# Attention of a hybrid decoder trunk: values matmuls one step later in TensorE's order, four probability buffers, a 40-column gating tile, nine weight slots

## The chip, the cores and the metric

The kernel runs on the 8 cores of one Trainium2 chip, cores 0 to 3 on one die and 4 to 7 on the other. Each core computes one batch element of the input; no data passes between cores. The metric is the device time of the slowest core in microseconds. Each core has TensorE (matmuls, PE in the profile, with weight loads shown as PEld), VectorE (DVE), ScalarE (ACT), GpSimd (POOL, here it only issues weight DMAs) and SyncE (SP, here it only moves x and the output). Each engine runs its own instructions strictly in the order in which the program wrote them, and waits on semaphores for the others.

## The reference, cut to what matters

Two layers, each of a token mixer and a gated MLP, D = 1024, 2048 tokens, 8 heads of 64. The part that the change touches is the attention of the mixer: each query attends to its own block of 256 keys (causal) and to the three earlier blocks with the largest gate, the product of the query and the block's mean key.

```python
for layer in range(DEPTH):
    h = rms_norm(x, norm_mix_g[layer])
    q, k, v, u, gates = jnp.split(h @ w_in[layer], splits, axis=-1)
    y_a = moba_attention(q, k, v) @ w_branch_a[layer]
    y_b = multiscale_pool(u, w_pool[layer], pool_scale[layer]) @ w_branch_b[layer]
    g = sigmoid(gates)
    x = x + (g[:, :, 0] * y_a + g[:, :, 1] * y_b) @ w_out[layer]
    x = x + conv_gated_mlp(rms_norm(x, norm_ffn_g[layer]), ...)
...
# inside moba_attention
gate = jnp.einsum('bhqd,bhnd->bhqn', qc, k_mean)
gate = jnp.where(jnp.arange(nb) < own, gate, NEG_INF)
_, sel = lax.top_k(gate, k_sel)
...
p = jax.nn.softmax(logits, axis=-1)
return (jnp.einsum('bhqnl,bhqnld->bhqd', p_sel, v_g)
        + jnp.einsum('bhql,bhld->bhqd', p_own, v_own))
```

## The kernel before

Everything stays in SBUF between layers. Weights come from HBM as tiles of 128 output columns, converted to bf16 by the DMA, into a ring of `RING` slots; GpSimd issues load i once tile i - RING has been used. The order of the tiles is `load_order`.

One layer is: projections for the first head pair; the attention stage (`mixer`); the gates; the output projection; the MLP in three passes. The attention stage runs over 4 head pairs m, 4 query chunks c of 512, 2 heads h and, within each, steps over pairs of key tiles: 40 steps for a head pair, 160 for a layer (`attention_steps`). A step s has four kinds of work:

- S: scores on TensorE, key tile by query chunk, into two PSUM banks; there are two such slots, s % 2 (banks 0 to 3). Lines L512 and L516 (the causal mask of the diagonal tiles).
- E: one exp on ScalarE from PSUM to `Pt` (L736), into buffer s % 3 of before.
- V: values on TensorE, `Pt` by `Vt`, 65 columns a matmul (the 65th sums the probabilities), into bank 4 or 5 (L532). Eight matmuls in most steps, two in the last one of a chunk and head.
- filler: projections of the next head pair and of the pooling branch, cut in pieces: `Pv` (L472), `Pq`, `Pk`, `Pu` (L465, two matmuls a piece, four pieces a chunk), in banks 6 and 7.

Around them: T, the transpose of the attention output of a chunk (L543), which VectorE then copies to `attnT` (L887); GA, the gate matmul (L580), its ranking on VectorE (Ga, Gb, Gc, the result in `btok`), and GB2 or GB3, the transpose of `btok` (L590), copied to rows 64 to 71 of `qz` (L1000); Umm, the pooling matmul (L570), copied by ScalarE (L759).

When the last piece of a k chunk is done, VectorE copies one head's half (L897), ScalarE the other (L746), and VectorE then reduces the sums of the key blocks (`ksum`, L843). A q chunk is copied in the same way (L892, L741). A u chunk is copied by ScalarE (L754) or later by VectorE (L908).

`attention_order` writes one list of these items, and each engine's program takes from it its own part in that order. So the list sets the order on every engine. In iteration s it holds S(s+1), E(s), the filler pieces due, whatever else is due, and V(s). T is put in the list of things to come for three steps behind the last V of its chunk; of T, Umm, GB2 and GB3 at most one goes in an iteration. Long projections alternate between banks 6 and 7; the short items (T, Umm, GA, GB) take the bank that the current projection does not use.

A bank is handed on by `claim`: the first writer of a bank waits for the one who emptied it last.

```python
def claim(b, *by):

    if b in emptied:
        pe.wait_ge(*emptied[b])
    emptied[b] = by
```

The scores' slot s % 2 is claimed with `("E", l, s)`, T's bank with `("attn", l, m, c)`, a k chunk's with `("k", l, m, c)` (the reduction), a q chunk's with `("q", l, m, c)` (ScalarE's half).

Of the kernel before, what the change touches and what calls it, by code (L numbers as in the profile page):

```python
# [40 lines left out]
CB_ONE = 320  # L41
NCB = 322

RING = 10
BASE = 16512
TOP = 229344
DEEP = {0: 0, 1: 11, 2: 23}
# [60 lines left out]
def attention_order(steps):  # L108
# [49 lines left out]
    def do(t):  # L158
# [12 lines left out]
        if kind == "u" and k == 3:  # L171
# [11 lines left out]
            for k2, (kind2, args) in enumerate(todo):  # L183
                waiting.append((now + 1 + k2 // 2, kind2, False, args))

    plan = m1_plan()
    when = {}
    for m in range(4):
# [7 lines left out]
    for s in range(len(steps)):  # L196
        now = s
        if s % 40 in (11, 23):
            due(gate_parts)
            due("GB2" if s % 40 == 11 else "GB3")  # L200
        if s + 1 < len(steps):
            order.append(("S", s + 1))
        order.append(("E", s))
        if s in when:
            q, left = when[s]
            while q and sum(p[0] for p in q) > left + 0.2:
                do(q.pop(0)[1])
        due()
        m, c, h, first, last, seg = steps[s]
        count["o"] += first  # L210
        order.append(("V", s, 4 + count["o"] % 2))
        if last and h == 1:
            waiting.append((now + 3, "T", True, (m, c)))
    while waiting:
        due(every=True)
    return order
# [27 lines left out]
def program(table, counting):  # L244
# [18 lines left out]
    with ExitStack() as es:  # L263
        top = [BASE]

        def at(name, shape, dt, off):
            return nc.alloc_sbuf_tensor_at(name, shape, dt, offset=off)
# [25 lines left out]
        o = top[0]  # L293
        offs = {}
        for name, n in (("pooled", 16384), ("attn", 16384), ("kz", 16384), ("qz", 8192), ("v", 8320),
                        ("P", 6144), ("atok", 2048), ("u", 4224), ("tA", 2112), ("tB", 2112),
                        ("mx", 1024), ("t16", 64), ("gm", 256), ("cA", 1024), ("cE", 1024),
                        ("rank", 256), ("btok", 2048), ("ksum", 64), ("ksb", 64), ("rec", 32)):
            offs[name] = o
            o += n  # L300
        if o > TOP:
# [3 lines left out]
        kz = at("kz", [128, 2, 2, S_LEN], BF16, offs["kz"])  # L305
        qz = at("qz", [128, 2, S_LEN], BF16, offs["qz"])
        Vt = at("Vt", [128, 2, 16, 2, 65], BF16, offs["v"])
        Pt = at("Pt", [128, 3, 1024], BF16, offs["P"])
        atok = at("atok", [128, 2, 4, 128], BF16, offs["atok"])
        ub = at("ub", [128, 2, 528], F32, offs["u"])  # L310
        tA = at("tA", [128, 528], F32, offs["tA"])
# [4 lines left out]
        cA = at("cA", [128, 8, 8, 8], BF16, offs["cA"])  # L316
        cE = at("cE", [128, 8, 8, 8], BF16, offs["cE"])
        rank = at("rank", [128, 64], F32, offs["rank"])
        btok = at("btok", [128, 2, 4, 128], BF16, offs["btok"])
        ksum = at("ksum", [128, 2, 8], F32, offs["ksum"])  # L320
        ksb = at("ksb", [128, 2, 2, 8], BF16, offs["ksb"])
        rec = at("rec", [128, 2, 4], F32, offs["rec"])
# [63 lines left out]
        def chunk(c):  # L386
            return slice(c * 512, (c + 1) * 512)
# [36 lines left out]
        def tensor_program():  # L424
# [51 lines left out]
            def mixer(l):  # L476
# [16 lines left out]
                for item in order:  # L493
# [25 lines left out]
                    elif kind == "V":  # L519
                        s, ob = item[1:]  # L520
                        m, c, h, first, last, segs = steps[s]
                        st, pi = m % 2, s % 3
                        if first:
                            claim(ob, "atok", l, m, c, h)
                        pe.wait_ge("E", l, s)
# [19 lines left out]
                    elif kind == "Pv":  # L545
                        m, c, k, b = item[1:]
                        w = weights(l, "v", m)
                        if k == 0:
                            claim(b, "v", l, m, c)
                        ins = project_v(w, n, c, b, k, k + 1)  # L550
                        if k == 3:
                            ins.then_inc(pe.sem, pe.mark("Pv", l, m, c))
                            if c == 3:
                                used(l, "v", m)
                    elif kind in ("Pq", "Pk", "Pu"):
                        m, c, k, b = item[1:]
                        w = weights(l, kind[1], m)
                        if k == 0:
                            claim(b, kind[1], l, m, c)
                        ins = project(w, n, c, b, 2 * k, 2 * k + 2)  # L560
                        if k == 3:
                            ins.then_inc(pe.sem, pe.mark(kind, l, m, c))
                            if c == 3:
                                used(l, kind[1], m)
                    elif kind == "Umm":
                        g, c, u, j, b = item[1:]
                        claim(b, "pooled", l, g, c)
                        pe.wait_ge("wpl")
                        pe.wait_ge("Umix", l, g, c)
                        t.matmul(bank(b), wpl[:, l, g, :], mx[:, :], start=True, stop=True).then_inc(  # L570
                            pe.sem, pe.mark("Umm", l, g, c))
                    elif kind == "GA":
                        m, c, b = item[1:]
                        claim(b, "gm", l, m, c)
                        pe.wait_ge("q", l, m, c)
                        pe.wait_ge("ksb", l, m)
                        for j in range(4):
                            for h in range(2):
                                a = (j * 2 + h) * 8
                                ins = t.matmul(bank(b, a, a + 8),  # L580
                                               qz[0:72, h, c * 512 + j * 128:c * 512 + (j + 1) * 128],
                                               ksb[0:72, m % 2, h, :], start=True, stop=True)
                        ins.then_inc(pe.sem, pe.mark("GA", l, m, c))
                    elif kind in ("GB2", "GB3"):
                        m, c, b = item[1:]
                        trb = bank(b).bitcast(BF16)
                        claim(b, "GB", l, m, c)
                        pe.wait_ge("btok", l, m, c)
                        for j in range(4):
                            ins = t.transpose(trb[:, j * 128:(j + 1) * 128], btok[:, c % 2, j, :], ident)  # L590
                        ins.then_inc(pe.sem, pe.mark("GBt", l, m, c))

            def gates(l):
# [104 lines left out]
        def scalar_program():  # L698
# [19 lines left out]
            def mixer(l):  # L718
# [8 lines left out]
                for item in order:  # L727
                    kind = item[0]
                    if kind == "E":
                        s = item[1]  # L730
                        segs = steps[s][5]
                        w, sl, pi = sum(x[2] for x in segs), s % 2, s % 3
                        act.wait_ge("S", l, s)
                        if s >= 3:
                            act.wait_ge("V", l, s - 3)
                        a.activation(Pt[:, pi, 0:w], ps[:, sl * 1024:sl * 1024 + w], AF.Exp, scale=0.125).then_inc(  # L736
                            act.sem, act.mark("E", l, s))
                    elif kind == "Pq" and item[3] == 3:
# [80 lines left out]
        def vector_program():  # L819
# [32 lines left out]
            def mixer(l):  # L852
# [17 lines left out]
                for item in order:  # L870
# [110 lines left out]
                    elif kind == "Gc":  # L981
# [8 lines left out]
                            dve.wait_ge("GBt", l, m - 1, c)  # L990
                        r4 = rank[:, :].rearrange("p (j h n) -> p j h n", j=4, h=2)
                        for h in range(2):
                            v.scalar_tensor_tensor(btok[:, c % 2, :, 64 + 32 * h:72 + 32 * h], r4[:, :, h, :], 3.0, mn,
                                                   ALU.is_ge, ALU.mult).then_inc(dve.sem, dve.mark("btok", l, m, c))
                    elif kind in ("GB2", "GB3"):
                        m, c, b = item[1:]
                        trb = bank(b).bitcast(BF16)
                        dve.wait_ge("GBt", l, m, c)
                        for h in range(2):
                            v.tensor_copy(qz[64:72, h, chunk(c)], trb[64 + 32 * h:72 + 32 * h, 0:512]).then_inc(  # L1000
                                dve.sem, dve.mark("GB", l, m, c))

            def gates(l):
# [189 lines left out]
```

## Time and profile before

| | us |
|---|---|
| median of 3 runs (2144.34 to 2147.32) | 2145.11 |
| the profiled execution, device time | 2146.74 |
| its span, slowest core (core 3) | 2145.7 |
| its span, fastest core (core 5) | 2134.8 |
| TensorE busy in the span | 1904.5 |
| VectorE busy | 1258.6 |
| ScalarE busy | 826.1 |
| first attention stage, about | 84.5 to 360 |
| second attention stage, about | 1118 to 1397 |

The span runs from the first to the last instruction of a core. Busy time of TensorE counts matmuls with modelled ends, so neighbours overlap a little; where the start of one row and the start of the next are subtracted, one gets what the engine took for it. "Idle before" a row, in square brackets in the timeline, is the time in which its engine did nothing, with what ended it.

### The profile page before, as it was taken

The page shows a single profiled execution, that of the slowest core. Times are in us where ns is not written, and L with a number is a line of the kernel's source. Part 1 is how long each engine was busy: PE and PEld are TensorE (multiplying, and loading weights), DVE is VectorE, ACT ScalarE, POOL GpSimd, SP SyncE. Part 2 cuts the span into 40 slices and gives each one's busy share as a digit, 9 for nine tenths or more (in the row PEclk, how much of TensorE's full clock was granted, in tenths as well). Part 3 has the DMA queues.
Part 4 walks back from the last instruction along what each step waited for, and adds up shares of the span by engine and source line. Part 5 has one row for each costly group of instructions (what it writes and reads, how often), then busy time and mean ns, then how long its engine had stood idle before and what let it go on. Part 6 is the DMA issues. An engine that isn't in the chain of part 4 may idle for free.

```text
span 2145.7 us, 31830 instructions; the slowest of 8 cores (2134.8 to 2145.7 us)
## 1 busy us (share of the span) xinstructions
PE 1904.5 (89%) x12288; PEld 945.7 (44%) x12288; DVE 1258.6 (59%) x1720; ACT 826.1 (39%) x995; POOL 125.1 (6%) x240
## 2 busy tenths in 40 slices
PE   1878878999999999999998887899999999999997
PEld 1644534444544444443455554444444434434444
DVE  2643554334678658658773544633456874874876
ACT  3366555222344124224436555622233430430443
POOL 1000000000000000000010000000001000000000
PEclk9999999999999999999999999999999999999998
DMA  9100100222122222222130010021203222213213
GB/s 221 18 14 2 31 11 11 34 41 45 28 40 33 39 35 31 38 40 27 19 57 11 6 26 11 11 35 30 45 15 55 35 33 36 38 27 45 32 18 157
DMA packets 38658, 79.56 MB, mean 37 GB/s; under 512 B 4320, under 2 KB 8544, under 8 KB 38496
## 3 DMA queue, kind: packets, MB, share of 16 engines
q0 software_dynamic: 33760, 60.39, 19.4%
q1 hardware_dynamic: 4752, 17.15, 2.4%
q8 instruction: 101, 1.65, 0.3%
q14 instruction: 45, 0.37, 0.1%
HBM read 129.51 MB, written 8.39 MB: 64 GB/s over the span
## 4 chain that ended last, share of the span: by engine, by line
PE 53%; DVE 23%; issue 12%; ACT 9%; DMA 2%; DVEq 0%; SPq 0%; ACTq 0%; POOL 0%; POOLq 0%
PE ps L465 18%; PE ps L651 13%; DVE tg L1059 10%; DVE tv L1059 6%; ACT tv L795 5%; PE ps L638 5%; PE ps L512 4%; PE ps L532 3%; PE ps L607 3%; PE ps L614 3%; ACT Pt L736 3%; PE ps L472 2%; DMA xs<-xt 2%; DVE hs L838 1%; PE ps L458 1%
## 5 line engine op out<-in xcount | busy, mean ns | idle before, releaser
L465 PE MATMUL ps<-hs,ring 128*128 128x512 bf16 x4608 | 1074.1, 384 | 70.3 <-DVE tv L1059 44.7
L465 PEld LDWEIGHTS ps<-hs,ring 128*128 128x128 bf16 x4608 | 446.0, 99 | 616.5 <-issue 119.3
L651 PE MATMUL ps<-hid,ring 128*128 128x512 bf16 x1408 | 308.8, 380 | 16.7 <-DVE hid L1038 15.1
L736 ACT ACTIVATE Pt<-ps 128x1024 bf16<-128x1024 f32 x320 | 277.6, 895 | 80.9 <-PE ps L512 47.5
L1059 DVE SCALAR_TENSOR_TENSOR tv<-ps,pv,tv 128x1024 f32<-128x1024 f32 (+2 forms) x176 | 225.8, 1283 | 119.0 <-ACT tv L795 109.8
L1059 DVE SCALAR_TENSOR_TENSOR tg<-ps,pv,tg 128x1024 f32<-128x1024 f32 (+2 forms) x176 | 225.0, 1279 | 32.5 <-ACT tg L795 23.4
L651 PEld LDWEIGHTS ps<-hid,ring 128*128 128x128 bf16 x1408 | 136.9, 98 | 183.4 <-issue 23.0
L801 ACT ACTIVATE tg<-tg 128x1024 f32<-128x1024 f32 x88 | 93.1, 1058 | 316.2 <-DVE tg L1059 316.1
L795 ACT ACTIVATE tg<-ps,pv 128x1024 f32<-128x1024 f32 x88 | 106.1, 1205 | 274.4 <-PE ps L465 270.7
L512 PE MATMUL ps<-qz,kz 72*128 72x512 bf16 (+3 forms) x640 | 184.1, 358 | 0.0
L532 PE MATMUL ps<-Vt,Pt 128*128 128x65 bf16 x2176 | 121.4, 196 | 55.9 <-ACT Pt L736 55.7
L532 PEld LDWEIGHTS ps<-Vt,Pt 128*128 128x128 bf16 x2176 | 102.7, 99 | 128.2 <-issue 101.9
L1009 DVE TENSOR_TENSOR s<-s,ps 128x512 f32<-128x512 f32 x64 | 44.0, 687 | 190.4 <-PE ps L607 190.4
L1071 DVE TENSOR_TENSOR xs<-xs,ps 128x512 f32<-128x512 f32 x128 | 87.3, 687 | 107.0 <-PE ps L651 107.0
L715 ACT ACTIVATE sq<-xs 128x512 bf16<-128x512 f32 x128 | 79.1, 630 | 150.1 <-DVE xs L1023 150.0
L1023 DVE TENSOR_TENSOR xs<-xs,ps 128x512 f32<-128x512 f32 x128 | 83.6, 684 | 51.4 <-PE ps L638 34.3
L638 PE MATMUL ps<-mergedT,ring 128*128 128x512 bf16 x512 | 112.8, 379 | 0.0
L1038 DVE TENSOR_TENSOR hid<-tg,tv 128x1024 bf16<-128x1024 f32 x88 | 107.0, 1216 | 0.6
L770 ACT ACTIVATE s<-ps 128x512 f32<-128x512 f32 x64 | 38.3, 598 | 177.3 <-PE ps L465 177.3
L795 ACT ACTIVATE tv<-ps,pv 128x1024 f32<-128x1024 f32 x88 | 104.5, 1188 | 0.0
L838 DVE SCALAR_TENSOR_TENSOR hs<-xs,pv,ps 128x512 bf16<-128x512 f32 x128 | 85.7, 742 | 11.9 <-PE ps L458 11.9
L398 POOL DMA_DIRECT2D ring<-w_in x64 | 34.1, 543 | 813.0 <-PE ps L532 324.2
(82 smaller groups left out, 1303.3 us busy)
## 6 DMA issues: line engine op xcount, KB each, us to landing
ring<-w_up POOLq DMA_DIRECT2D x88, 256.0 KB, 3.8
ring<-w_in POOLq DMA_DIRECT2D x64, 256.0 KB, 4.4
xs<-xt SPq DMA_DIRECT2D x16, 512.0 KB, 28.1
yt<-yst SPq DMA_DIRECT2D x16, 512.0 KB, 2.7
ring<-w_down POOLq DMA_DIRECT2D x32, 224.0 KB, 3.7
ring<-w_ab POOLq DMA_DIRECT2D x16, 256.0 KB, 4.5
ring<-w_out POOLq DMA_DIRECT2D x16, 256.0 KB, 5.2
ring<-w_down POOLq DMA_DIRECT2D x16, 256.0 KB, 3.8
```

Of the source, the lines that this page charges most:

```text
L465: ins = t.matmul(bank(b), w[:, kc, :], hs[:, c, kc, :], start=(kc == 0), stop=(kc == 7))
L512: ins = t.matmul(ps[:, a:a + w], kz[0:72, st, h, kt * 128:(kt + 1) * 128], qz[0:72, h, c * 512 + qo:c * 512 + qo + w], start=True, stop=no ...
L532: ins = t.matmul(bank(ob, j * 128, j * 128 + 65), Pt[:, pi, a:a + 128], Vt[:, st, kt, h, :], start=fresh, stop=(last if j >= 2 else kt == ...
L638: ins = t.matmul(bank(b), w[:, kc, :], mergedT[:, kc, chunk(c)], start=(kc == 0), stop=(kc == 7))
L651: ins = t.matmul(bank(b), w[:, kc, :], hid[:, kc, chunk(c)], start=(kc == 0), stop=(kc == hi - lo - 1))
L736: a.activation(Pt[:, pi, 0:w], ps[:, sl * 1024:sl * 1024 + w], AF.Exp, scale=0.125).then_inc(act.sem, act.mark("E", l, s))
L795: a.activation(t, ps[:, p0:p0 + 1024], AF.Identity, bias=pv[:, pb + PV_CB + col:pb + PV_CB + col + 1], scale=pv[:, pb + PV_CW2 + col:pb + ...
L801: a.activation(t, t, AF.Silu).then_inc(act.sem, act.mark("silu", l, i, hf))
L838: v.scalar_tensor_tensor(out, xs[:, c, kc, :], pv[:, GCOL[n] + kc:GCOL[n] + kc + 1], bank(7), ALU.mult, ALU.mult).then_inc(dve.sem, dve.ma ...
L1038: v.tensor_tensor(hid[:, i - FPASS[[i < 8, i < 15, True].index(True)][0], hf * 1024:(hf + 1) * 1024], tg[:, hf, :], tv[:, hf, :], ALU.mult ...
L1059: v.scalar_tensor_tensor(t[:, lo_t:], ps[:, p0 + lo_t - d:p0 + 1024 - d], pv[:, pb + col0 + col:pb + col0 + col + 1], t[:, lo_t:], ALU.mul ...
L1071: v.tensor_tensor(xs[:, c, m, :], xs[:, c, m, :], bank(DOWN_BANKS[k % 8]), ALU.add).then_inc(dve.sem, dve.mark("dadd", l, p, m, c))
```

## The change

It has four parts. V(s) goes into the list in iteration s+1 instead of s (`values(s - 1)` at the end of the iteration); its T follows three steps behind that. `Pt` gets a fourth buffer, and E(s) waits for V(s-4). `btok` holds 40 columns a tile instead of 128, with the two heads' gates at columns 0 and 32, so its transpose gives 40 rows. The ring has nine slots instead of ten.

```diff
-RING = 10
+RING = 9
...
+    def values(s):
+        m, c, h, first, last, seg = steps[s]
+        count["o"] += first
+        order.append(("V", s, 4 + count["o"] % 2))
+        if last and h == 1:
+            waiting.append((now + 3, "T", True, (m, c)))
...
         due()
-        m, c, h, first, last, seg = steps[s]
-        count["o"] += first
-        order.append(("V", s, 4 + count["o"] % 2))
-        if last and h == 1:
-            waiting.append((now + 3, "T", True, (m, c)))
+        if s > 0:
+            values(s - 1)
+    values(len(steps) - 1)
...
-                        ("P", 6144), ("atok", 2048), ("u", 4224), ("tA", 2112), ("tB", 2112),
+                        ("P", 8192), ("atok", 2048), ("u", 4224), ("tA", 2112), ("tB", 2112),
...
-        Pt = at("Pt", [128, 3, 1024], BF16, offs["P"])
+        Pt = at("Pt", [128, 4, 1024], BF16, offs["P"])
...
-        btok = at("btok", [128, 2, 4, 128], BF16, offs["btok"])
+        btok = at("btok", [128, 2, 4, 40], BF16, offs["btok"])
...
-                        st, pi = m % 2, s % 3
+                        st, pi = m % 2, s % 4
...
-                            ins = t.transpose(trb[:, j * 128:(j + 1) * 128], btok[:, c % 2, j, :], ident)
+                            ins = t.transpose(trb[0:40, j * 128:(j + 1) * 128], btok[:, c % 2, j, :], ident)
...
-                        if s >= 3:
-                            act.wait_ge("V", l, s - 3)
+                        if s >= 4:
+                            act.wait_ge("V", l, s - 4)
...
-                            v.scalar_tensor_tensor(btok[:, c % 2, :, 64 + 32 * h:72 + 32 * h], r4[:, :, h, :], 3.0, mn,
+                            v.scalar_tensor_tensor(btok[:, c % 2, :, 32 * h:32 * h + 8], r4[:, :, h, :], 3.0, mn,
...
-                            v.tensor_copy(qz[64:72, h, chunk(c)], trb[64 + 32 * h:72 + 32 * h, 0:512]).then_inc(
+                            v.tensor_copy(qz[64:72, h, chunk(c)], trb[32 * h:32 * h + 8, 0:512]).then_inc(
```

Lines of the changed kernel are five higher from here on: its scores are L517, its values L537, T is L548, projections L470 and L477, Umm L575.

The first place is on TensorE, layer 0, head pair 1, where the first k chunk of head pair 2 ends (ring_58 is its weight tile). Before:

```order
L465 MATMUL ps<-hs,ring_58 128x512 x4
L532 MATMUL ps<-Vt,Pt 128x65 x8
L512 MATMUL ps<-qz,kz 128x256
L516 MATMUL ps<-cbs 128x128
L465 MATMUL ps<-hs,ring_58 128x512 x4
L532 MATMUL ps<-Vt,Pt 128x65 x8
L512 MATMUL ps<-qz,kz 128x512 x2
```

In the changed kernel, from the same four projection matmuls on:

```order
L470 MATMUL ps<-hs,ring_58 128x512 x4
L548 MATMUL ps<-cbs,atok 128x128 x4
L537 MATMUL ps<-Vt,Pt 128x65 x8
L517 MATMUL ps<-qz,kz 128x256
L521 MATMUL ps<-cbs 128x128
L470 MATMUL ps<-hs,ring_58 128x512 x4
L537 MATMUL ps<-Vt,Pt 128x65 x8
L517 MATMUL ps<-qz,kz 128x512 x2
```

T(1,1) (L548), which stood one iteration ahead of the first row, now stands between the k chunk that ends in the first row and the next one, and the values groups are those of V54 and V55 instead of V55 and V56. T has bank 6, and so has the next k chunk.

On VectorE at the same place, before:

```order
L1000 COPY qz<-ps 8x512 x2
L887 COPY attnT<-ps 128x512
L897 CAST kz<-ps 64x512
L843 TENSOR_REDUCE ksum<-ps 128x2
L877 RECIPROCAL rec<-ps 128x4
```

And in the changed kernel:

```order
L1005 COPY qz<-ps 8x512 x2
L902 CAST kz<-ps 64x512
L848 TENSOR_REDUCE ksum<-ps 128x2
L892 COPY attnT<-ps 128x512
L902 CAST kz<-ps 64x512
```

The copy of T's result has moved behind the half copy and the reduction of the k chunk.

The second place is on TensorE at the start of head pair 1, where the last q chunk (ring_55) ends and the v projection of head pair 2 (ring_57) begins. Before:

```order
L465 MATMUL ps<-hs,ring_55 128x512 x4
L543 MATMUL ps<-cbs,atok 128x128 x4
L532 MATMUL ps<-Vt,Pt 128x65 x8
L512 MATMUL ps<-qz,kz 128x512 x2
L472 MATMUL ps<-ring_57,hs 128x128 x8
L570 MATMUL ps<-mx,wpl 128x512
L532 MATMUL ps<-Vt,Pt 128x65 x2
L512 MATMUL ps<-qz,kz 128x512 x2
L472 MATMUL ps<-ring_57,hs 128x128 x16
L532 MATMUL ps<-Vt,Pt 128x65 x8
```

In the changed kernel:

```order
L470 MATMUL ps<-hs,ring_55 128x512 x4
L537 MATMUL ps<-Vt,Pt 128x65 x2
L517 MATMUL ps<-qz,kz 128x512 x2
L477 MATMUL ps<-ring_57,hs 128x128 x8
L548 MATMUL ps<-cbs,atok 128x128 x4
L537 MATMUL ps<-Vt,Pt 128x65 x8
L517 MATMUL ps<-qz,kz 128x512 x2
L477 MATMUL ps<-ring_57,hs 128x128 x16
L575 MATMUL ps<-mx,wpl 128x512
L537 MATMUL ps<-Vt,Pt 128x65 x2
```

T has moved from ahead of the first v piece (both in bank 7) to behind it, into bank 6; Umm has moved one iteration down.

## Rows read from the trace of the kernel before

**Rows 1.** The cores: span, mean granted TensorE clock.

```profile
core 3: 2145.7 us, clock 0.981
core 5: 2134.8 us, clock 0.985
```

**Rows 2.** Busy time by stage: both attention stages; columns: us, PE, PEld, DVE, ACT, POOL, PEclk, DMA.

```profile
84.50:360.00 275.50, 221.89 (x2419) 132.07 (x2416) 139.62 (x308) 166.06 (x206) 7.39 (x14) 0.96 0.11 16
...
1118.00:1397.00 279.00, 226.73 (x2450) 135.86 (x2448) 140.96 (x310) 166.29 (x207) 7.93 (x15) 0.95 0.11 16
```

**Rows 3.** Waits, whole span: who waits for whom, us in total, times, longest.

```profile
PE ps L532 <- ACT Pt L736: 55.7, 66, 1.5
...
ACT kz L746 <- DVE kz L897: 37.9, 24, 2.3
...
ACT qz L741 <- DVE qz L892: 37.3, 24, 2.8
...
PE ps L580 <- DVE ksb L953: 9.7, 8, 1.6
```

**Rows 4.** Timeline at the first place, all engines: start, us, what, [idle before].

```profile
176.48 1.02 PE L465 MATMUL ps<-hs,ring 128*128 128x512 bf16 x4
...
177.34 0.41 PE L532 MATMUL ps<-Vt,Pt 128*128 128x65 bf16 x8
...
177.75 1.02 PE L465 MATMUL ps<-hs,ring 128*128 128x512 bf16 x4
178.38 0.59 ACT L746 ACTIVATE kz<-ps 64x512 bf16<-64x512 f32 x1 [2.33 <-DVE kz L897]
179.00 1.30 ACT L736 ACTIVATE Pt<-ps 128x1024 bf16<-128x1024 f32 x2
179.08 0.69 DVE L843 TENSOR_REDUCE ksum<-ps 128x2 f32<-128x512 f32 x1 [0.79 <-ACT kz L746]
...
180.17 0.40 PE L532 MATMUL ps<-Vt,Pt 128*128 128x65 bf16 x8 [1.40 <-ACT Pt L736]
...
180.41 0.59 PE L512 MATMUL ps<-qz,kz 72*128 72x512 bf16 x2
```

**Rows 5.** Timeline where the first q chunk of head pair 2 ends.

```profile
195.16 1.03 PE L465 MATMUL ps<-hs,ring 128*128 128x512 bf16 x4
...
196.63 0.59 ACT L741 ACTIVATE qz<-ps 64x512 bf16<-64x512 f32 x1 [1.30 <-DVE qz L892]
197.25 1.02 ACT L736 ACTIVATE Pt<-ps 128x1024 bf16<-128x1024 f32 x1
...
197.48 0.38 PE L543 MATMUL ps<-cbs,atok 128*128 128x128 bf16 x4 [1.30 <-ACT qz L741]
...
199.05 0.60 PE L512 MATMUL ps<-qz,kz 72*128 72x512 bf16 x2
```

**Rows 6.** Timeline at the second place.

```profile
154.51 1.03 PE L465 MATMUL ps<-hs,ring 128*128 128x512 bf16 x4
...
155.38 0.39 PE L543 MATMUL ps<-cbs,atok 128*128 128x128 bf16 x4
...
156.42 0.59 ACT L741 ACTIVATE qz<-ps 64x512 bf16<-64x512 f32 x1 [1.86 <-DVE qz L892]
...
156.81 0.61 PE L472 MATMUL ps<-ring,hs 128*128 128x128 bf16 x8 [0.36 <-DVE attnT L887]
...
159.71 0.38 PE L512 MATMUL ps<-qz,kz 72*128 72x512 bf16 x1
```

**Rows 7.** Timeline of ScalarE at the start: the squares of x pieces 1, 12 and 13 to 16.

```profile
10.20 1.06 ACT L809 ACTIVATE sq<-xs 128x1024 bf16<-128x1024 f32 x1
...
48.84 1.06 ACT L809 ACTIVATE sq<-xs 128x1024 bf16<-128x1024 f32 x1 [4.00 <-DMA xs<-xt]
...
51.29 4.11 ACT L809 ACTIVATE sq<-xs 128x1024 bf16<-128x1024 f32 x4
```

**Rows 8.** The page, parts 5 and 6: output projection and its weight loads.

```profile
L638 PE MATMUL ps<-mergedT,ring 128*128 128x512 bf16 x512 | 112.8, 379 | 0.0
...
ring<-w_out POOLq DMA_DIRECT2D x16, 256.0 KB, 5.2
```

More of the change, by code:

```diff
@@ L295, in program @@
         for name, n in (("pooled", 16384), ("attn", 16384), ("kz", 16384), ("qz", 8192), ("v", 8320),
-                        ("P", 6144), ("atok", 2048), ("u", 4224), ("tA", 2112), ("tB", 2112),
+                        ("P", 8192), ("atok", 2048), ("u", 4224), ("tA", 2112), ("tB", 2112),
                         ("mx", 1024), ("t16", 64), ("gm", 256), ("cA", 1024), ("cE", 1024),
-                        ("rank", 256), ("btok", 2048), ("ksum", 64), ("ksb", 64), ("rec", 32)):
+                        ("rank", 256), ("btok", 640), ("ksum", 64), ("ksb", 64), ("rec", 32)):
             offs[name] = o
@@ L731, in mixer @@
                         segs = steps[s][5]
-                        w, sl, pi = sum(x[2] for x in segs), s % 2, s % 3
+                        w, sl, pi = sum(x[2] for x in segs), s % 2, s % 4
                         act.wait_ge("S", l, s)
-                        if s >= 3:
-                            act.wait_ge("V", l, s - 3)
+                        if s >= 4:
+                            act.wait_ge("V", l, s - 4)
                         a.activation(Pt[:, pi, 0:w], ps[:, sl * 1024:sl * 1024 + w], AF.Exp, scale=0.125).then_inc(
```

## The prediction

> **What bounds the kernel now.** I read four views: the cores, the busy time by stage, the waits, and the timeline at the places where the change moves something.
>
> The slowest core is core 3, with a span of 2145.7 us [rows 1]. In the busy time by stage the reader is to look at TensorE, the first pair of columns. In the two attention stages it is busy 221.9 of 275.5 us and 226.7 of 279.0 us, and ScalarE 166 us of each [rows 2]. So TensorE idles 53.6 and 52.3 us there, 106 us in all, and nobody else is full. Attention is bound by TensorE plus the time in which it waits.
>
> The waits tell for whom [rows 3]. Over half is one kind: the values matmuls (L532) wait 66 times, 55.7 us, for the exp (L736). The exp alone is not slow. In 48 cases ScalarE itself had stood still for a VectorE copy of half a projection (L746, L741: 37.9 and 37.3 us), because the copies of a projected chunk stand in its queue ahead of the next exp.
>
> The timeline shows one such wait [rows 4]. The last two of the four matmuls issued at 176.48 end a k projection. VectorE copies one half, ScalarE copies the other at 178.38, and only then runs the exp, at 179.00. TensorE meanwhile does a values group, scores and four more projection matmuls, and stops for 1.40 us until 180.17. This chain begins at the end of a projection, so it begins earlier if the projection stands earlier in TensorE's queue.
>
> **The change, part by part.**
>
> *Values one step later.* It is tempting to expect all 55.7 us back. But the scores have two PSUM slots, s % 2, and the change leaves them: S(s+3) claims the slot that E(s+1) empties. Before, TensorE stops at V(s+1) with all scores up to s+2, all projection pieces up to step s+1 and all values up to s issued. After, it stops at S(s+3), with exactly the same work issued. The wait moves from the values to the scores, and its end is still that of E(s+1). What is won is smaller: between two such stops the projection that starts the chain stands one values group earlier, so the chain starts earlier by that group. A group of eight takes 0.24 us (180.17 to 180.41 [rows 4]); one of two a quarter, 0.06. Four projection matmuls of 512 columns take 0.86 (176.48 to 177.34), so two of them, or the two of a scores step, 0.43. Every wait for the exp listed is longer than this, or about as long, so each gives its group and not more. In the places that follow, S, E, V and P stand for scores, exp, values and projection pieces of a step.
>
> For one head pair with k and q projections in it (six of the eight: three in each layer) I add up:
>
> - k, first chunk. The transpose T of the attention output moves behind the last k piece. Its copy to attnT moves behind the ksum reduction on VectorE, whose own wait is for ScalarE's half. Behind T, the next k projection claims T's bank 6. The reduction starts 179.08 and takes 0.69, the 0.42 copy follows: bank free about 180.2. Before, TensorE resumed at 180.17 with V, then S at 180.41. After, it resumes about 180.2 with four k matmuls (0.86), V 0.24, and S only at 181.3: 0.9 us later [rows 4]. V57, a group of two, is replaced by V56, one of eight, ahead of the next chain: another 0.18. Together **+1.07**.
> - Two further k waits, two q waits, two u waits: 6 × 0.24 = **-1.44**.
> - q, first chunk. T stood just behind the q projection and waited 1.30 us for the q copies of its bank [rows 5]. After, V65, S68 and a q piece (0.24 + 0.43 + 0.43) stand ahead of T, which then waits 0.2. TensorE reaches its next stop at about 197.85 and is released by the exp, which ends 198.28, 0.14 later as elsewhere; the debt of one group is already off: 198.18 against 199.05. **-0.87**.
> - last chunk. T(.,3) was ahead of a v projection that then waited 0.36 for bank 7 [rows 6]. After, T takes bank 6 one step later and waits for the q copy (ScalarE, 156.42 + 0.59, less 0.24), so it goes at 156.9. V 0.24, S 0.43, two v pieces 0.9, Umm 0.2, V 0.06 follow, and S46 comes at 158.96 instead of 159.71: the wait of V44 for an exp held up by the pooled copy is gone. **-0.75**.
> - first chunk: T one step later no longer waits for the gating copy of bank 7 (0.28, in four of six): **-0.19** on average. This small wait I read from the timeline in the same way.
>
> Sum -2.18 for each of six, **-13.1 us**. In the last head pair of each layer the five waits of the list give 0.2 each: **-2.0**. There T and Umm also swap order and bank at two places. The nearest row is the copy of 0.59 to 0.69 that the next claimant waits for; I bound this by -3 and +3 for all four and take 0.
>
> *Four probability buffers.* E(s) waits for V(s-4) where it waited for V(s-3). V(s-4) is issued ahead of S(s), for which the exp waits anyway. Cost nothing; with three buffers, E(s) would wait for V(s-3), which stands just ahead of S(s) too.
>
> *Gating tile of 40 columns.* The memset at the start shrinks while everything waits for x. The 64 transposes still stream 128 columns; the copies keep their shape. Nothing.
>
> *Nine slots: the start.* Ten weight tiles of 512 KB in HBM are issued in the first 7 us and share the DMA engines with x. ScalarE squares each x piece as it lands: twelve pieces from 10.20 to 48.84, so 3.5 us for a piece. After the weights are in, four more pieces are squared back to back in 4.11 us, so a piece needs at most 1.4 us when it has the engines alone [rows 7]. A weight tile thus costs about 3.5 - 1.4 = 2.1 us. The tenth is now fetched after 81 us, when the engines are idle. The 12th piece, 48.84, starts the chain over statistics and scaling to the first projection, so all moves by **-2.0 us**; bounds are 0 (if the piece lands ahead of the tile all the same) and -3. The Trainium skill (DMA: Bandwidth & Descriptors, opening table) gives about 27 GiB/s for an engine; 512 KB over 16 engines is then an estimate of 1.1 us. By it the sum would be 0.9 us smaller. The rows, which have all cores loading at once, say more, and I go by them.
>
> *Nine slots: later.* No wait of TensorE for a weight tile is among those of the profile. The tightest place is the output projection, which holds eight tiles to its last chunk: the eighth, wo7, is now issued when the gates end and lands 5.2 us later; seven groups of eight matmuls, 112.8 / 64 = 1.76 us each, come first, 12.3 us [rows 8]. Nothing; if that cover were gone it would be 5 us in each layer.
>
> **Sum**: -13.1 - 2.0 - 2.0 = -17.1 us. The profiled execution took 2146.7 us for its span of 2145.7; it comes to 2129.6. It lay 1.6 us above the median of the runs, so I predict 2128.0 us.
>
> **Rivals.**
>
> 1. *The lag gives nothing.* If the chains are not anchored at the projections but at the previous exp, the release comes at the same time and only the start is won: about 2143, within the noise. For it: two score slots. Against: ScalarE idles 2.33 and 1.30 us before its copies [rows 4, 5], so it waits for the projection and not for itself. 8%.
> 2. *All 55.7 us go*: 2145 - 56 - 2 = 2087. It needs TensorE to find other work while the exp is late; with the claims on the scores' slots there is none. 1%.
> 3. *Slower: the moved T.* At the first k chunk its bank hands 1.07 us to the next projection. The change moves all 32 transposes. If every one met its copy behind a waiting reduction or pooled copy, they would cost 34 us against 66 × 0.22 + 2 won: about 2163. It decides from 20 on (then over 2149). Against: at the q and last chunks VectorE is idle behind the q copy, and T's copy goes at once [rows 5, 6]. 4%.
> 4. *The clock comes back too.* The granted clock averages 0.96 and 0.95 in the two attention stages, against 0.981 over the span: some stretches there run at 1.2 instead of 2.4 GHz [rows 1, 2]. Over these stages that is 0.04 × 275.5 + 0.05 × 279 = 25 us of full-speed time. If fewer stops gave half back: 2128 - 12.5, about 2115.5. Against: the stops for the key sums (L580, 9.7 us in eight, up to 1.6 us [rows 3]) stay. The Trainium skill (TensorE: Matmul & The Clock Gate, the part on psum-queue depth-cycling) states that short idles between groups of matmuls that cycle through PSUM banks bring the half clock; that speaks for this rival. 9%.
>
> My forecast has 78%. Its own range is 2121 to 2136: the unknown swaps ±3, the start +2/-1, and ±3 for the slowest core's clock, whose stretches at half rate cost some 1.7 us each and fall as they like. The range to 8 in 10, reaching toward rival 4 and part of rival 1, is 2119 to 2138. A difference under 0.2% (4.3 us) can't be told from none. Faster by more: forecast, rivals 2 and 4, less a tail, 0.87; within: 0.09; slower: 0.04.
>
> **What would show it.** The wait of the values for the exp should nearly vanish, and one of the scores (L517 of the changed kernel) for the exp should stand in its place, some 60 times and about 40 us. At the first k chunk a projection should wait about 1.5 us for attnT, six times. T's wait for the q copy should fall from 1.3 to about 0.2 each, and a new one of about 0.8 appear at the last chunk. The first projection should start near 59.4 instead of 61.4. Each attention stage should be 7 to 8 us shorter, all others as long as before. I am wrong if the new wait plus the old remainder is as long as 55.7 us, or if T waits, or makes others wait, in more places than these.

## The result and the profile after

The changed kernel takes 2131.98 us, the kernel before 2147.32 us in the same series (medians). The ratio is 0.9928, interval [0.9913, 0.9944]: 15.4 us, or 0.7%, faster. The forecast was 2128.0 in a range of 2119 to 2138.

In the profiled execution cores 0 and 1 had a long stretch of lower clock in the first MLP, as cores 2 and 3 had in attention in that of experiment 3, so core 3, the one of [rows 1] to [rows 7], is shown here, and the means of experiment 3 are over the other six cores. The view of the cores:

```profile
core 1: 2144.5 us, clock 0.968
...
core 3: 2121.2 us, clock 0.985
```

For the stages a mean over the eight cores is the steadier number. "Attention" below is the time from the first scores matmul of a layer to its first branch matmul (L607 before, L612 after), read from each core's timeline. Before, the two stages took 280.7 and 279.8 us; after, 271.8 and 273.3. That is 15.4 us for both together (560.5 to 545.1), as large as the whole gain. The first projection starts at 59.1 instead of 60.5, mean of the cores; on core 3 at 58.1 instead of 61.4.

The windows of [rows 2] stop short of the end of the two stages of core 3, at 360 and 1397, where the stages end at 366.7 and 1402.4. Over the whole stages, with the same columns, before:

```profile
84.50:366.70 282.20, 228.54 (x2436) 134.48 (x2434) 139.62 (x308) 168.63 (x209) 7.39 (x14) 0.95 0.10 16
1120.20:1402.40 282.20, 229.75 (x2436) 135.94 (x2434) 139.62 (x308) 168.21 (x209) 7.40 (x14) 0.95 0.10 16
```

And after:

```profile
81.00:350.40 269.40, 224.59 (x2436) 137.32 (x2434) 138.29 (x308) 166.27 (x209) 7.39 (x14) 0.97 0.11 16
1104.90:1377.30 272.40, 225.40 (x2436) 137.89 (x2434) 138.11 (x308) 166.87 (x209) 7.39 (x14) 0.97 0.11 16
```

TensorE's idle time on core 3 went from 53.7 and 52.5 us to 44.8 and 47.0. Its busy time fell too, by 8.3 us in both stages together, at a granted clock of 0.97 instead of 0.95. That second part is of this core: in the mean of the eight, TensorE is busy for 451.1 us of both stages before and 451.3 after, and idles 109.5 and 93.8. What the change wins is idle time.

The waits of TensorE on core 3 after, against [rows 3]:

```profile
PE ps L517 <- ACT Pt L741: 32.8, 45, 1.5
PE ps L470 <- DVE attnT L892: 12.7, 6, 2.1
...
PE ps L585 <- DVE ksb L958: 6.8, 8, 1.3
...
PE ps L548 <- DVE rec L882: 4.1, 3, 1.9
...
PE ps L548 <- DVE cA L984: 3.4, 3, 1.9
```

The 55.7 us in 66 waits of the values are gone, and 32.8 us in 45 waits of the scores (L517) stand in their place. The longest is as long as before. Two new waits have come: six times a projection waits 2.1 us for T's copy, and six times T itself (L548, the last two rows) waits, 7.5 us in all.

The timeline after at the first place, to be read beside [rows 4]:

```profile
170.92 1.02 PE L470 MATMUL ps<-hs,ring 128*128 128x512 bf16 x4
171.78 0.39 PE L548 MATMUL ps<-cbs,atok 128*128 128x128 bf16 x4
...
172.83 0.59 ACT L751 ACTIVATE kz<-ps 64x512 bf16<-64x512 f32 x1 [1.92 <-DVE kz L902]
173.45 1.30 ACT L741 ACTIVATE Pt<-ps 128x1024 bf16<-128x1024 f32 x2
173.53 0.69 DVE L848 TENSOR_REDUCE ksum<-ps 128x2 f32<-128x512 f32 x1 [0.79 <-ACT kz L751]
174.13 0.41 DVE L892 COPY attnT<-ps 128x512 bf16<-128x512 bf16 x1
174.69 1.86 PE L470 MATMUL ps<-hs,ring 128*128 128x512 bf16 x4 [2.11 <-DVE attnT L892]
```

T goes at once, but its copy stands behind the reduction, and the next projection, whose bank T has, behind the copy. TensorE resumes 3.77 us after the projection began; before it was 3.69 (176.48 to 180.17). It has then four projection matmuls ahead of the next scores. Here they took 1.66 us (174.69 to the values at 176.35) and not 0.86. The granted clock is the third column from the end in the view by stretch: full up to the end of the stop, and half, 1.2 GHz, behind it:

```profile
170.92:174.58 3.66, 1.66 (x21) 0.95 (x18) 1.70 (x3) 1.72 (x3) 0.00 (x0) 1.00 0.00 0
174.69:177.90 3.21, 3.21 (x15) 1.43 (x16) 0.00 (x0) 0.06 (x1) 0.00 (x0) 0.50 0.00 0
```

The first q chunk after, against [rows 5], where T had waited 1.30 us:

```profile
193.06 0.59 ACT L746 ACTIVATE qz<-ps 64x512 bf16<-64x512 f32 x1 [1.30 <-DVE qz L897]
...
193.68 1.02 ACT L741 ACTIVATE Pt<-ps 128x1024 bf16<-128x1024 f32 x1
...
193.91 0.27 PE L548 MATMUL ps<-cbs,atok 128*128 128x128 bf16 x2 [0.19 <-ACT qz L746]
```

And the last chunk, against [rows 6]:

```profile
150.51 0.68 PE L517 MATMUL ps<-qz,kz 72*128 72x512 bf16 x2
...
151.03 0.61 PE L477 MATMUL ps<-ring,hs 128*128 128x128 bf16 x8
...
151.47 0.59 ACT L746 ACTIVATE qz<-ps 64x512 bf16<-64x512 f32 x1 [2.84 <-DVE qz L897]
...
152.32 0.38 PE L548 MATMUL ps<-cbs,atok 128*128 128x128 bf16 x4 [0.69 <-DVE cA L984]
```

The v piece (L477) no longer waits, and T waits 0.69 us instead. The view puts this wait down to VectorE's cA, but the kernel lets T wait only for its bank, which ScalarE's q copy empties, and for the attention output, and T goes 0.26 us behind the end of the q copy (152.06), as it does at the q chunk (193.65 and 193.91). The six waits of this kind on core 3 are 0.69, 0.79, 1.10, 1.10, 1.88 and 1.89 us, so this place is the shortest. Where T waits 1.88 us (at 1175.4), VectorE had part of the gate ranking ahead of its half of the q copy.

### The profile page after: what moved, and what is told of

Same layout as the page of the kernel before. It is cut to its first block, busy times and chain, and to the rows that moved or that the text cites. A ratio compares the mean times of both kernels' runs of the same rounds, so it can differ in the third digit from the quotient of the medians.

```text
span 2144.5 us, 31843 instructions; the slowest of 8 cores (2121.2 to 2144.5 us)
## 1 busy us (share of the span) xinstructions
PE 1931.6 (90%) x12288; PEld 960.8 (45%) x12288; DVE 1256.8 (59%) x1720; ACT 823.1 (38%) x995; POOL 125.0 (6%) x240
## 4 chain that ended last, share of the span: by engine, by line
PE 60%; DVE 20%; issue 10%; ACT 7%; DMA 2%; SPq 0%; DVEq 0%; ACTq 0%; POOL 0%; POOLq 0%
PE ps L470 24%; PE ps L656 15%; DVE tg L1064 9%; DVE tv L1064 5%; PE ps L517 5%; PE ps L643 5%; ACT tv L800 4%; PE ps L619 3%; PE ps L612 3%; PE ps L477 2%; PE ps L537 2%; ACT Pt L741 2%; DMA xs<-xt 2%; DVE hs L843 1%; PE ps L463 1%
## 5 line engine op out<-in xcount | busy, mean ns | idle before, releaser
L470 PE MATMUL ps<-hs,ring 128*128 128x512 bf16 x4608 | 1090.2, 388 | 75.9 <-DVE tv L1064 37.8
L470 PEld LDWEIGHTS ps<-hs,ring 128*128 128x128 bf16 x4608 | 450.5, 99 | 635.9 <-issue 188.0
L656 PE MATMUL ps<-hid,ring 128*128 128x512 bf16 x1408 | 321.5, 392 | 14.1 <-DVE hid L1043 14.1
L517 PE MATMUL ps<-qz,kz 72*128 72x512 bf16 (+3 forms) x640 | 183.4, 357 | 33.4 <-ACT Pt L741 32.9
L537 PEld LDWEIGHTS ps<-Vt,Pt 128*128 128x128 bf16 x2176 | 107.9, 100 | 59.9 <-issue 10.1
L537 PE MATMUL ps<-Vt,Pt 128*128 128x65 bf16 x2176 | 122.2, 197 | 1.4 <-ACT Pt L741 1.4
L843 DVE SCALAR_TENSOR_TENSOR hs<-xs,pv,ps 128x512 bf16<-128x512 f32 x128 | 85.7, 742 | 12.5 <-PE ps L463 12.5
L403 POOL DMA_DIRECT2D ring<-w_up x88 | 46.5, 528 | 612.2 <-PE ps L470 288.9
```

Of the source, the lines that this page charges most:

```text
L470: ins = t.matmul(bank(b), w[:, kc, :], hs[:, c, kc, :], start=(kc == 0), stop=(kc == 7))
L517: ins = t.matmul(ps[:, a:a + w], kz[0:72, st, h, kt * 128:(kt + 1) * 128], qz[0:72, h, c * 512 + qo:c * 512 + qo + w], start=True, stop=no ...
L537: ins = t.matmul(bank(ob, j * 128, j * 128 + 65), Pt[:, pi, a:a + 128], Vt[:, st, kt, h, :], start=fresh, stop=(last if j >= 2 else kt == ...
L656: ins = t.matmul(bank(b), w[:, kc, :], hid[:, kc, chunk(c)], start=(kc == 0), stop=(kc == hi - lo - 1))
L843: v.scalar_tensor_tensor(out, xs[:, c, kc, :], pv[:, GCOL[n] + kc:GCOL[n] + kc + 1], bank(7), ALU.mult, ALU.mult).then_inc(dve.sem, dve.ma ...
```

## The experiments

There were twelve runs; the last two repeat the kernel before and experiment 2, one profile each. Each is compared with the kernel before on the same chip. "Attention" is the sum of both stages, mean of eight cores: 560.5 us before, 545.1 after. A difference to the changed kernel is the difference of the two ratios, in us of the kernel before.

**1. The lag alone.** The kernel of before, with `values(s - 1)` and nothing else.

```diff
+        if s > 0:
+            values(s - 1)
+    values(len(steps) - 1)
...
 RING = 10
 Pt = at("Pt", [128, 3, 1024], BF16, offs["P"])
```

> The kernel of before with the values one step later in the list and nothing else: three probability buffers, ten slots, the wide gating tile. Theory (the gain comes from the chains that start at a projection; buffers and slots don't matter in attention): both attention stages shorter by 7 to 9 us together 15, first projection as in before, median 14 to 16 us below before, with the same 12 to 13 us of projections waiting for attnT in six places. Rival (the fourth buffer is what lets the exp run ahead): with three buffers the exp waits for V(s-3), and the gain is under 5 us.

Measured: ratio 0.9929 [0.9916, 0.9943], the same as the whole change. Attention 544.6. The waits are those of the changed kernel on the same core (core 4):

```profile
PE ps L517 <- ACT Pt L741: 33.2, 45, 1.5
PE ps L470 <- DVE attnT L892: 12.7, 6, 2.1
```

So the lag, with the transposes that move with it, is the whole gain. The fourth buffer, for which the tile and the slot were given up, brings nothing that can be measured.

**2. Nine slots alone.**

```diff
-RING = 10
+RING = 9
```

> The kernel of before with nine ring slots and nothing else. Theory (a tenth tile is not fetched while x lands): first projection about 1.5 to 2 us earlier over the eight cores, everything else as before, median 1.5 to 2 us below before (within the noise of one run, hence the starts by core). Rival (slots cost something later): 1 to 5 us longer in the stages behind the gates, median at or above before.

Measured: 1.0005 [0.999, 1.0021]. Attention 560.3, first projection at 58.8 in that profile. Its interval reaches from 2.1 us faster to 4.5 us slower, so the ratio alone can't rule out the 2 us of the theory. The start is taken up again in experiment 9.

**3. All but the lag.** The changed kernel with the values in their own step.

```diff
-        if s > 0:
-            values(s - 1)
-    values(len(steps) - 1)
+        values(s)
```

> The changed kernel with the values back in their own step; four buffers, narrow tile and nine slots stay. Theory: same as nine slots alone, 1.5 to 2 us below before, attention stages as long as before, values waiting for the exp 66 times and 55 us. Rival (four buffers or the narrow tile bring a part): attention stages shorter by 2 us or more each.

Measured: 1.0004 [0.9987, 1.002]. Attention 561.6 (six cores). The values wait again (core 4):

```profile
PE ps L535 <- ACT Pt L739: 56.5, 67, 1.5
```

**4. T of the second chunk put back.** The changed kernel, with one number. It moves the six transposes behind which the k projections wait, and no other.

```diff
-            waiting.append((now + 3, "T", True, (m, c)))
+            waiting.append((now + (2 if c == 1 else 3), "T", True, (m, c)))
```

> The changed kernel with one thing put back: the transpose T of the second query chunk of each head pair goes in the iteration in which it stood before, so its copy is ahead of the ksum reduction again. Theory: the six waits of a projection for attnT (12.7 us in all) vanish, six waits of the scores for the exp (about 1.2 us each) come in their place, and 6 x 1.07 = 6.4 us are won against the changed kernel: ratio to before about 0.990, 21 us below before. Rival (those waits only lie beside the exp's and cost nothing): as the changed kernel, 15 us below before.

Measured: 0.9892 [0.9871, 0.9913], 7.7 us below the changed kernel by the ratios, with an interval of 4.5 us to either side; attention 535.0, 10.1 us below it. The waits on core 4, where the changed kernel had 33.2 us in 45 for the exp and 12.7 us in six for attnT:

```profile
PE ps L517 <- ACT Pt L741: 39.4, 50, 1.5
```

The six waits for attnT are gone, 12.7 us, and 6.2 us have come back as waits for the exp: 6.5 us net, against the 6.4 of the prediction's term. The rest fits the clock. From the clock records, the two stages held 42.2 us at 1.2 GHz after (mean of the cores) and hold 34.1 here; at half rate, 8.1 us less is worth up to 4.0. Together they give up to 10.5, where 10.1 were measured. Over all cores TensorE's idle time fell by 6.3 us and its busy time by 3.7. The rival that the new waits cost nothing is out.

**5. One more step of lag.** Values in iteration s+2, T where the changed kernel has it, but for the six of a last chunk (first three head pairs of each layer): there the pooling matmul Umm takes T's place, and T goes one iteration later.

```diff
-        if s > 0:
-            values(s - 1)
+        if s > 1:
+            values(s - 2)
+    values(len(steps) - 2)
     values(len(steps) - 1)
...
-            waiting.append((now + 3, "T", True, (m, c)))
+            waiting.append((now + 2, "T", True, (m, c)))
```

> The changed kernel with the values two steps behind the exp's list position instead of one (V(s) in iteration s+2), T in the same iterations as in the changed kernel. Theory (two score slots: the stop is at the scores in either case, and a further step moves projections and stop by the same amount): the same time as the changed kernel within 3 us, the scores still waiting for the exp about 45 times and 33 us. Rival (each step of lag gives its own slack): another 13 us less, the scores' wait falls by a third.

Measured: 0.9937 [0.9924, 0.995], attention 544.7. On core 4:

```profile
PE ps L518 <- ACT Pt L742: 33.8, 46, 1.9
...
PE ps L576 <- DVE cA L985: 8.9, 6, 2.0
```

No gain, and the scores wait for the exp as long as before, as two score slots say. The first step of lag moved the stop from the values to the scores; the second moves nothing relative to the stop. The run is not quite clean: where T waited at a last chunk, Umm now waits (L576, 8.9 us in six), so what stands against a gain is the wait for the exp rather than the time.

**6. ScalarE's copies behind the next exp.** On ScalarE's list alone, the half copies of k and q chunks change places with the exp that follows.

```diff
+                late = []
+                held = []
                 for item in order:
+                    if item[0] == "Pq" and item[3] == 3 or item[0] == "Pk" and item[3] == 3:
+                        held.append(item)
+                    elif item[0] == "E":
+                        late += [item] + held
+                        held = []
+                    else:
+                        late.append(item)
+                for item in late + held:
                     kind = item[0]
```

> The changed kernel with ScalarE's half copies of the k and q chunks placed behind the next exp in its list instead of ahead of it; nothing else moves. Theory (the exp is late because ScalarE stands at a copy that waits for VectorE): most of the 33 us of scores waiting for the exp go; the ksum reductions and the bank hand-overs come about 1 us later, which gives some back; 12 to 25 us below the changed kernel. Rival (the exp is simply ScalarE's own load): no change, the wait stays at 30 us or more.

Measured: 0.9822 [0.9808, 0.9836], 23 us below the changed kernel; attention 515.8, 29.3 below. On core 4:

```profile
PE ps L470 <- DVE attnT L902: 12.7, 6, 2.1
...
PE ps L517 <- ACT Pt L751: 5.0, 14, 0.4
```

The wait for the exp falls from 33.2 to 5.0 us with the same exps and copies. So the wait came from the order on ScalarE and not from its load. At the first place the exp now runs ahead of the copy:

```profile
173.71 1.02 ACT L751 ACTIVATE Pt<-ps 128x1024 bf16<-128x1024 f32 x1 [0.27 <-PE ps L521]
...
175.36 0.59 ACT L761 ACTIVATE kz<-ps 64x512 bf16<-64x512 f32 x1 [0.63 <-DVE kz L912]
```

**7. Weights held back at the start.** GpSimd issues three weight tiles and then the one-hot rows, and holds the next six tiles and the pooling weights until the 14th x piece has landed.

```diff
+                if i == 3:
+                    pool.wait_ge("x", 3, 1)
...
-            onehots = {RING - 1: 0, index[(1, "q", 0)] + RING - 1: 1}
+            onehots = {2: 0, index[(1, "q", 0)] + RING - 1: 1}
```

> The changed kernel with GpSimd holding back all weight tiles but the first three, and the pooling weights, until the 14th x piece has landed; the one-hot rows are fetched behind the third tile. Theory (each tile that shares the DMA engines with x costs its start about 2 us): six tiles and the pooling weights off, first projection 12 to 15 us earlier, at about 45, and the time as much lower. Rival (x is bound by its own queue or by HBM shared with the other cores): first projection at 57 or later.

Measured: 0.9879 [0.9865, 0.9893], 10.5 us below the changed kernel. First projection at 48.6 instead of 59.1, attention 544.8. On core 3 x pieces are now squared mostly 1.2 to 1.4 us apart from the fifth on, but the 12th comes at 36.01, 9.5 earlier than in the changed kernel (45.53), where the theory wanted 12 or more:

```profile
32.97 1.06 ACT L816 ACTIVATE sq<-xs 128x1024 bf16<-128x1024 f32 x1 [0.20 <-DMA xs<-xt]
36.01 1.06 ACT L816 ACTIVATE sq<-xs 128x1024 bf16<-128x1024 f32 x1 [1.98 <-DMA xs<-xt]
```

Seven transfers less (six tiles and the pooling weights) win 10.5 us: 1.5 us each on average, not 2.1.

**8. The three edits together.** Those of experiments 4, 6 and 7.

> The changed kernel with the three edits together: T of the second chunk put back, the copies behind the next exp, the weights held back at the start. Theory: the three gains add up where they don't share a stop, about 6 + 18 + 13 = 37 us below the changed kernel, 2095. Rival (they share the same stops in attention): 10 us less than the sum.

Measured: 2069.92 us, 0.9648 [0.9634, 0.9661]: the fastest kernel here, 3.5% below before. It is 60 us below the changed kernel, where the three alone give 7.7 + 22.8 + 10.5 = 41. Part of this surplus of 19 us lies in the ratios of experiments 4 and 6, whose intervals are 4.5 and 3 us to either side. By attention it is 11 us: 494.6 is 50.5 below the changed kernel, where the two edits that touch it gave 10.1 and 29.3.

**9. Where the surplus is, and three terms by themselves.** Edits 4 and 6 without the start:

> The changed kernel with two of the three edits: T of the second chunk put back and ScalarE's copies behind the next exp; the start as in the changed kernel. The two alone took 10 and 29 us off the two attention stages together (mean of the cores). Theory (with the exp's waits gone nothing lies beside the six waits of 2.1 us for attnT any more, so all of them count in full): more than the sum, 29 + 13 plus what the granted clock gives back, attention 495 to 505 us instead of 545. Rival (they add up): 506 us. Where the three edits together beat their sum only by the start, this kernel shows no surplus.

Measured: 0.9693 [0.9679, 0.9706], attention 495.1. The surplus is in attention: against experiment 6, putting T back saves 20.7 us instead of 10.1. The busy time of core 4 over the first attention stage, the core with the longest one of experiment 6, in experiment 6 and here:

```profile
84.60:346.30 261.70, 228.68 (x2435) 140.59 (x2433) 138.37 (x308) 168.26 (x209) 7.39 (x14) 0.94 0.11 17
```

```profile
82.00:330.10 248.10, 218.76 (x2404) 137.36 (x2433) 138.72 (x308) 168.49 (x209) 7.42 (x14) 0.97 0.12 18
```

TensorE is busy for 218.8 instead of 228.7 us, at 0.97 instead of 0.94 of the clock; the records of some 30 matmuls are missing in the second row (x2404), which accounts for a part of it. In the mean of all cores and over both stages the busy time fell by 7.7 us, from 449.4 to 441.7. The time at 1.2 GHz fell from 47.8 to 32.4 us, which at half rate is worth 7.7. The waits for attnT fall from 12.7 to 2.0 on this core, and nothing comes back for the exp, which keeps its 5.0. TensorE's idle time fell by 13.0 us in the mean of the cores. Idle time and clock together are the 20.7. In experiment 4 they were 6.3 and 3.7: there the exp's waits took half of the idle time back, and the clock gave half as much.

T of the third and fourth chunk put back, in the changed kernel; those of the last head pair stay where they are:

```diff
-            waiting.append((now + 3, "T", True, (m, c)))
+            waiting.append((now + (2 if c >= 2 else 3), "T", True, (m, c)))
```

> The changed kernel with the transposes T of the third and fourth query chunk of the first three head pairs put back in the iterations in which they stood before; that of the first and second stay moved. Theory (the two terms of the prediction: these moves won 0.87 and 0.75 where the lag alone would have given about 0.24 and 0.06): 6 x (0.63 + 0.69) = 8 us lost against the changed kernel, attention stages together about 553 us instead of 545, and six waits of T for the q copies again. Rival (these moves do nothing): 545.

Measured: 0.9981 [0.9971, 0.999], attention 552.9: 7.8 us lost, against 7.9 from the prediction's terms. By the ratios it is 11.4 us, with intervals that hold the 8. The waits of before are back (core 4):

```profile
PE ps L548 <- ACT qz L746: 7.8, 6, 1.3
```

Half of what the change wins thus hangs on where these twelve transposes landed. Taken with experiment 4, where six others cost 10.1 us, these eighteen transposes lost about 2 us on balance. The lag with them left in place should then win some 18 us, if the effects add up; no run has it.

Two more profiles of the start:

> The kernel of before once more, one look, for the start of the first projection on eight cores with ten slots. The two looks with ten slots so far gave a mean start of 60.5 and 59.7, the ones with nine 59.1, 58.8, 59.0, 58.9, 60.3 and 60.6. Theory (nine slots win 2 us): 60.5 or more. Rival (a tile at the end of the weight queue costs x little): anything from 59 to 61.

> Nine slots alone once more, one look. Theory (nine slots win 2 us): mean start below 59. Rival: anything from 59 to 61, as with ten.

Measured: mean start 60.5 with ten slots and 60.1 with nine; device times 2143.4 and 2145.6. Over all profiles the start is 60.5, 59.7, 60.5 with ten, and 59.1, 58.8, 59.0, 58.9, 60.3, 60.6, 60.3, 60.0, 60.1 with nine: 60.2 against 59.7. That is 0.6 us where I had 2.0, and the profiles of one kind scatter by more. Where the kinds were profiled in one series, the start with nine is earlier by 0.8 (59.7, and 58.8, 59.0, 58.9) and by 0.4 (60.5, and 60.3, 60.0, 60.1). So there seems to be a gain, of well under 2 us.

## Why the prediction was right, and where a step missed

*What bounds attention*: right. In the mean of the cores TensorE's idle time went down, from 109.5 to 93.8 us, and its busy time did not.

*The wait moves from the values to the scores*: right, and shown by three kernels: the wait in its new place after, the lag alone with the same gain, and as long a wait with another step of lag. Rivals 1 and 2 are out.

*The chains start at the projections*: right as far as shown. Experiment 6 cut them on ScalarE and took 28 of 33 us of the wait; no run moved a projection alone.

*The sum*: attention was to lose 15.1 us and lost 15.4. That it came this close is in part luck. T of the first k chunk was to cost 6.4 us. It costs 6.5 by the waits, but 10.1 with the clock, of which the sum had nothing. The other terms came to -21.5 in the forecast and to -25.5 in the runs (experiment 4 is 25.5 below before): two errors of some 4 us that cancel, and where the second lies is open. T of the third and fourth chunk is not in it: 7.9 forecast, 7.8 measured.

*Waits announced*: too many. 45 waits and 33 us of the scores, where I announced some 60 and 40. Six waits for attnT of 2.1 us, where I announced 1.5. That figure was mis-subtracted from my own times: the work ahead of the claim ends at about 178.0 and the bank is free at 180.2. The sum did not use it. T's wait is 0.19 at the q chunk (0.2 announced), and at the last chunk 0.69 at the place of [rows 6] (0.8 announced) but 1.24 in the mean of the six, up to 1.89. One place stood for six there.

*Nine slots: the start, -2.0 us*: this is the step that failed. The profiles give 0.4 to 0.8 within a series, and the slots alone give a ratio of 1.0005, whose interval is too wide to tell. I priced a tile at 2.1 us from pieces that shared the engines and pieces that did not; by experiment 7 seven transfers give 1.5 us each on average. And the tile taken away is the last but two in GpSimd's queue. The 12th x piece, which starts the chain, lands when that queue is nearly done, so what leaves the end of the queue frees in good part the last four pieces. The landings bear this out: with ten slots (the kernel before) the last of GpSimd's transfers lands at 50.1, 2.4 us behind the 12th piece (47.7), with nine (experiment 2) at 45.9, as the 12th piece does (46.0), mean of the cores. It stays a reading: no run took a tile from another place of the queue. The Trainium skill (DMA: Bandwidth & Descriptors, Queues, rings and completion order) states that an engine takes turns between the rings that have work. By it a tile at the end of its ring costs x only while x still shares with it, which agrees with the small change here. The estimate of 1.1 us from the table of the same page of the Trainium skill was nearer to both than my own 2.1.

*The clock (rival 4)*: the change brought 42.2 us at 1.2 GHz in attention for 44.8: 1.3 us, not 12.5. Fewer stops alone don't lift it: experiment 6 has far fewer and 47.8. The six stops at attnT did hold it down, as experiments 4 and 9 show.

Between 2128.0 and 2132.0, 2.2 us are the kernel before itself, which took 2147.3 us in this series and 2145.1 in the one from which the forecast was made. The 1.8 that are left are about the error of the start.

## What to carry to other kernels

When a consumer is moved a step later, first ask what the producer's own slots let run ahead: with two score slots the stop moves and does not go, and what is won is only the work that moved from ahead of the late chain's start to behind it. Look at the chain itself before buying buffers: here one exchange of copy and exp on ScalarE was worth more than the lag, and it cost no memory. And list what else an order generator moves with the item; of the transposes that rode along, twelve won 8 us and six lost 10, in a change that won 15.

## What had not been expected

A stop of 2.1 us in an otherwise fuller stream costs more than its length. With the stops for the exp gone, taking six such stops away won 20.7 us for 12.7 us of waiting. In the attention stages of the changed kernel, over the eight cores, the clock falls to 1.2 GHz within 1.5 us of the end of 26 of the 42 stops at attnT that the traces show whole, and of none of the 96 stops for the exp of more than 0.9 us. The length of the stop alone does not decide it: behind 18 waits of T of about 1.9 us it never falls in this kernel, and in experiment 6 it falls behind 15 of 17. What else decides is open.
